# Widening 128-column products to 256 columns, and moving some loads and splits, in a two-layer attention trunk

### What is the reference?

```python
D_MODEL, SEQ, DEC_SEQ, PAST_LEN, FOX_HEADS, MLA_HEADS = 2048, 512, 64, 512, 16, 16
# layer 0, gated forgetting attention: u = rms_norm(x); q, k, v, gate, f = u @ fox_w_in
#   per head of 128: q, k = rms_norm(q), rms_norm(k); F = cumsum(log_sigmoid(f + bias))
#   p = softmax(q @ k.T * scale + F[query] - F[key], causal)
#   x = x + ((p @ v) * gate) @ fox_w_out
# shared by the next layer: compressed latent (512) and rotary key (64) of the stream
# layer 1, latent attention: q from a latent of 512, k and v of each head = latent @ w_ukv
#   p = softmax(q_nope @ k.T + q_rope @ k_rope.T, causal); y = x + ((p @ v) * gate) @ mla_w_out
```

### Which lines change?

The last key tile of `o` in both attentions and `s0` in both attentions now span 256 columns instead of 128. For `o` the buffers of the probabilities are twice as wide, and GpSimd zeroes them once. Two weight units of the first product are no longer loaded between the inputs but behind them and the constants. A load for the second column of a later product moves from the end of the output projection to the start of the next block. `split_o_lo` subtracts a unit in one instruction instead of two, the splits of the output projection's operand in the last head stand at other places on ScalarE, VectorE and GpSimd, and one square root on GpSimd moves.

```diff
--- before.py
+++ after.py
@@ -293,7 +293,6 @@
 
     AHEAD = {0: (1,), 6: (2, 3), 11: (4, 5), 16: (6, 7)}
     FORGET = {1: (0, 1), 2: (2, 3), 3: (4, 5), 4: (6, 7)}
-    WEIGHTS = {3: 2, 5: 3}
     UNITS = KT // UK
 
     def __init__(self, c, K, H, free_at):
@@ -341,8 +340,6 @@
                 G.load(sp, 0, u)
             if u == 1:
                 sp.dma_start(self.wf[:], d["w_f"]).then_inc(self.wf_in.sem, 16)
-            if u in self.WEIGHTS:
-                G.load(sp, 0, self.WEIGHTS[u])
         sp.dma_start(K.ident[:], d["ident"]).then_inc(self.consts.sem, 16)
         for dst, name in K.loads:
             sp.dma_start(dst[:], d[name]).then_inc(self.consts.sem, 16)
@@ -615,7 +612,7 @@
         self.scratch_end = place.cur[0]
 
 
-        self.first = [0, P, 2 * P, 3 * P]
+        self.first = [0, P, 2 * P, 2 * P]
         self.pt = [(place(f"b_pt{j}hi", [P, SEQ - f], F32R), place(f"b_pt{j}lo", [P, SEQ - f], F32R))
                    for j, f in enumerate(self.first)]
         self.ptn = place("b_ptn", [P, TT, 2, NEW], F32R)
@@ -909,7 +906,7 @@
                 op = eng.transpose(b[:, t * P:(t + 1) * P], self.raw[:, t, "qk".index(name), :], K.ident[:, :])
         elif name in ("s0", "s1", "s2", "s3"):
             i = int(name[1])
-            n = (i + 1) * P
+            n = max(i + 1, 2) * P
             self.wait_out_of(eng, g, "q")
             self.wait_out_of(eng, g, "k")
             q = slice(i * P, (i + 1) * P)
@@ -976,7 +973,7 @@
             def body(h, last, g):
 
                 for u in range(U):
-                    if h is not None and not (last and u + R >= U) and not (g is None and u + R in A.WEIGHTS.values()):
+                    if h is not None and not (last and u + R >= U):
                         n = u + R
                         G.load(sp, h + n // U if n >= U else h, n % U)
                     if h is None:
@@ -1031,7 +1028,7 @@
             pool.memset(H.ss[:], 1.0).then_inc(zero.sem, 1)
             pool.memset(H.rs[:], 1.0).then_inc(zero.sem, 1)
             pool.memset(H.half[:], -0.5).then_inc(zero.sem, 1)
-            for x in (H.ptn[:], H.v[:, SM, :, :]):
+            for x in (H.ptn[:], H.v[:, SM, :, :], H.pt[NT - 1][0][:], H.pt[NT - 1][1][:]):
                 pool.memset(x.bitcast(F32), 0.0).then_inc(zero.sem, 1)
             A.pool(pool)
             pool.wait_ge(A.consts.sem, A.n_const)
@@ -1051,7 +1048,7 @@
                 if not (isinstance(g, int) and g == 0):
                     H.var.wait(pool, g, 1)
                     pool.tensor_tensor(H.rstd[:], H.ss[:], H.half[:], ALU.pow).then_inc(H.rst.sem, 1)
-            pool.wait_ge(zero.sem, 6)
+            pool.wait_ge(zero.sem, 8)
             steps(pool, HEADS, lambda g, last: head(g))
 
         @block.scalar
@@ -1136,7 +1133,7 @@
                     H.act_take(act_, h, SM, G)
             A.act_first(act_, G)
             body(0, False, None)
-            act_.wait_ge(zero.sem, 6)
+            act_.wait_ge(zero.sem, 8)
             with act_.Fori(1, HEADS - 1) as h:
                 body(h, False, h - 1)
             body(HEADS - 1, True, HEADS - 2)
@@ -1214,7 +1211,7 @@
             dve.wait_ge(A.gain_in.sem, 16)
             A.dve_first(dve, G)
             body(0, False, None)
-            dve.wait_ge(zero.sem, 6)
+            dve.wait_ge(zero.sem, 8)
             with dve.Fori(1, HEADS - 1) as h:
                 body(h, False, h - 1)
             body(HEADS - 1, True, HEADS - 2)
@@ -1260,7 +1257,7 @@
                             if slot == s:
                                 H.pe_job(pe, g, name)
             body(0, False, None)
-            pe.wait_ge(zero.sem, 6)
+            pe.wait_ge(zero.sem, 8)
             with pe.Fori(1, HEADS - 1) as h:
                 body(h, False, h - 1)
             body(HEADS - 1, True, HEADS - 2)
@@ -1338,8 +1335,7 @@
         hi, lo, smp = self.act
         k = slice(u * UK, (u + 1) * UK)
         eng.wait_ge(self.hi_o.sem, u + 1)
-        for i in range(u * UK, (u + 1) * UK):
-            eng.tensor_tensor(lo[:, i, :], self.o[:, i, 0:SEQ], hi[:, i, :].bitcast(F32), ALU.subtract)
+        eng.tensor_tensor(lo[:, k, :], self.o[:, k, 0:SEQ], hi[:, k, :].bitcast(F32), ALU.subtract)
         eng.tensor_tensor(smp[:, k, NEW:2 * NEW], self.o[:, k, SEQ:SEQ + NEW], smp[:, k, 0:NEW].bitcast(F32),
                           ALU.subtract).then_inc(self.lo_o.sem, 1)
 
@@ -1397,7 +1393,6 @@
         if self.ahead:
             for u in range(3, self.ahead.units):
                 self.ahead.load(sp, 0, u)
-            self.ahead.load(sp, 1, 0)
         F.sp_tail(sp)
 
     def act_(self, act_):
@@ -1796,6 +1791,7 @@
         dve.tensor_tensor(flat(q[:])[:, :, 0:HD], v[:, :, 0:HD], wide_to(e_rstd[:, 0:M], HD), ALU.mult).then_inc(sc.sem, 1)
 
     def sync(sp):
+        Gd.load(sp, 1, 0)
         Gd.load(sp, 1, 1)
         sp.wait_ge(fin.stored.sem, 8 * 16)
         sp.wait_ge(fin.squared.sem, 4 * TT)
@@ -2112,8 +2108,8 @@
     FINAL = ["kp", (0, 0), (0, 1), "s3", "ka", (0, 2), "s2", "new", (0, 3), "s1", "s0", (0, 4), "sa", "sb", (1, 0), (1, 1),
              "p3", (1, 2), "pn", "p2", "p1", (1, 3), (1, 4), (2, 0), "on", "p0", (2, 1), "g", (2, 2), "ont", (2, 3), (2, 4),
              (3, 0), "o", *((u, t) for u in range(3, KT // UK) for t in range(TT) if (u, t) != (3, 0))]
-    LOW_AT = {(2, 4): 4, (3, 3): 5, (4, 3): 6}
-    SPLIT_AT = {"T2": 0, "T6": 1, "T7": 2, (0, 1): 3, (1, 3): 4, (2, 3): 5, (3, 3): 6}
+    LOW_AT = {(0, 4): 4, (1, 3): 5, (2, 1): 6}
+    SPLIT_AT = {"T2": 0, "s0": 1, "sb": 2, "T6": 3, (0, 0): 4, (0, 2): 5, (1, 1): 6}
     JOBS = [n for n in ORDER if n[0] != "T"]
     SPLITS = ["kp", "ka", "new", "p3", "pn", "p2", "p1", "p0", "qn", "qr"]
     HALF = [slice(0, NT), slice(NT, 2 * NT + 1)]
@@ -2574,9 +2570,9 @@
             pool.memset(H.rs[:], 1.0).then_inc(H.zero.sem, 1)
             pool.memset(H.half[:], -0.5).then_inc(H.zero.sem, 1)
             tail.last_e.used.wait(pool, HEADS // 2 - 1, LT)
-            for x in (H.ptn[:], H.v_past[:, NT, :, :], H.nqr[:]):
+            for x in (H.ptn[:], H.v_past[:, NT, :, :], H.nqr[:], H.pt[NT - 1][0][:], H.pt[NT - 1][1][:]):
                 pool.memset(x.bitcast(F32), 0.0).then_inc(H.zero.sem, 1)
-            pool.wait_ge(H.zero.sem, 6)
+            pool.wait_ge(H.zero.sem, 8)
 
             def root(h, half):
                 t = H.HALF[half]
@@ -2584,21 +2580,22 @@
                 pool.tensor_tensor(H.rstd[:, t], H.ss[:, t], H.half[:, t], ALU.pow).then_inc(H.rst.sem, 1)
             for h, pair in enumerate(LAST_TWO):
                 root(h, 0)
-                if h == 1:
-                    tail.root(pool, LAST_TWO[1])
                 root(h, 1)
                 tail.scale(pool, pair)
                 tail.rotate(pool, pair)
+                if h == 0:
+                    tail.root(pool, LAST_TWO[1])
             with pool.Fori(2, HEADS - 1) as h:
                 root(h, 0)
                 root(h, 1)
             root(HEADS - 1, 0)
             H.kv_done.wait(pool, HEADS - 1, 2)
+            for u in (0, 1):
+                proj.split_o_lo(pool, u)
             H.scaled.wait(pool, HEADS - 2, 1)
-            proj.split_o_lo(pool, 0)
+            for u in (2, 3):
+                proj.split_o_lo(pool, u)
             root(HEADS - 1, 1)
-            for u in (1, 2, 3):
-                proj.split_o_lo(pool, u)
             H.new_done.wait(pool, HEADS - 1, 1)
             H.kv_done.wait(pool, HEADS - 1, NT)
             pool.wait_ge(proj.lo_o.sem, U - 1)
@@ -2611,7 +2608,7 @@
                 for name in H.order(h):
                     if isinstance(name, tuple):
                         u, t = name
-                        if t == (2 if u else 0) and u + 1 < U - 1:
+                        if t == 2 and u + 1 < U - 1:
                             G2.make_hi(act_, 0, u + 1)
                         if (u, t) in H.SPLIT_AT:
                             proj.split_o_hi(act_, H.SPLIT_AT[u, t])
@@ -2661,7 +2658,7 @@
             tail.act(act_)
             act_.wait_ge(H.zero.sem, 1)
             body(0, False, None, 0)
-            act_.wait_ge(H.zero.sem, 6)
+            act_.wait_ge(H.zero.sem, 8)
             with act_.Fori(0, HEADS // 2 - 1) as pair:
                 body(pair * 2 + 1, False, pair * 2, 1)
                 body(pair * 2 + 2, False, pair * 2 + 1, 0)
@@ -2679,7 +2676,7 @@
                 for name in H.order(h):
                     if isinstance(name, tuple):
                         u, t = name
-                        if u and t == 2 and u + 1 < U - 1:
+                        if t == (2 if u else 3) and u + 1 < U - 1:
                             G2.make_lo(dve, 0, u + 1)
                         if (u, t) in H.LOW_AT:
                             dve.wait_ge(proj.lo_o.sem, H.LOW_AT[u, t])
@@ -2697,8 +2694,6 @@
                             H.dve_job(dve, g, name, o_all)
                             if name == "p1":
                                 H.dve_scale_gate(dve, g)
```

(6 more changed lines are left out.)

### What does the profiler show before the change?

How to read it: one execution, slowest core, us unless ns; L and a number is a source line. 1 busy time by engine, 2 the same in 40 slices (tenths; PEclk the granted TensorE clock), 3 DMA queues, 4 the chain that set the end, 5 groups by cost and what they waited for, 6 DMA issues and landing times. The chain is left out here.

```text
span 2207.1 us, 33523 instructions
## 1 busy us (share of the span) xinstructions
PE 2193.7 (99%) x11713; PEld 1875.8 (85%) x11713; DVE 1116.1 (51%) x2657; ACT 953.9 (43%) x2226; POOL 231.2 (10%) x249
## 2 busy tenths in 40 slices
PE   9999999999999999999999999999999999999999
PEld 6888888888888888888888988888899999998887
DVE  6545554445555445555224244444477777765232
ACT  5444444444444444453223433344455566664111
POOL 0100000000000000000000001332150000012000
PEclk9999999999999999999999999999999999999999
DMA  5333333333323333334432333434321211112542
GB/s 180 104 103 109 101 101 94 104 106 108 95 89 109 101 101 105 108 102 124 153 103 83 109 101 99 135 118 135 121 99 48 62 48 56 48 62 69 172 128 92
DMA packets 108756, 225.27 MB, mean 102 GB/s; under 512 B 10721, under 2 KB 49889, under 8 KB 108561
## 3 DMA queue, kind: packets, MB, share of 16 engines
q1 hardware_dynamic: 108688, 224.35, 32.4%
HBM read 191.42 MB, written 32.89 MB: 102 GB/s over the span
## 5 line engine op out<-in xcount | busy, mean ns | idle before, releaser
L213 PE MATMUL bank<-b_whi,x_hi 128*128 128x512 f32 x1016 | 401.8, 395 | 0.9 <-DVE b_wlo L196 0.9
L213 PE MATMUL bank<-b_whi,x_lo 128*128 128x512 f32 x1016 | 396.5, 390 | 0.0
L213 PE MATMUL bank<-b_wlo,x_hi 128*128 128x512 f32 x1016 | 396.4, 390 | 0.0
L196 DVE SCALAR_TENSOR_TENSOR b_wlo<-b_raw,g_fox,b_whi 128x512 fp32r<-128x512 f32 x254 | 179.0, 744 | 135.7 <-ACT b_whi L183 135.1
L183 ACT ACTIVATE b_whi<-b_raw,g_fox 128x512 fp32r<-128x512 f32 x254 | 169.1, 714 | 151.3 <-PE bank L213 133.9
L213 PEld LDWEIGHTS bank<-b_whi,x_lo 128*128 128x128 f32 x1016 | 190.7, 188 | 41.0
L213 PEld LDWEIGHTS bank<-b_whi,x_hi 128*128 128x128 f32 x1016 | 190.9, 188 | 37.3 <-DVE b_wlo L196 1.1
L213 PEld LDWEIGHTS bank<-b_wlo,x_hi 128*128 128x128 f32 x1016 | 190.9, 188 | 35.3
L213 PE MATMUL bank<-m_whi,x_hi 128*128 128x512 f32 x320 | 125.0, 391 | 0.0
L213 PE MATMUL bank<-m_wlo,x_hi 128*128 128x512 f32 x320 | 124.6, 389 | 0.0
L213 PE MATMUL bank<-m_whi,x_lo 128*128 128x512 f32 x320 | 124.6, 389 | 0.0
(11 more groups left out here) (505 smaller groups left out, 5105.0 us busy)
## 6 DMA issues: line engine op xcount, KB each, us to landing
b_raw<-w_fox SPq DMA_DIRECT2D x127, 512.0 KB, 3.5
m_raw<-w_mla SPq DMA_DIRECT2D x40, 512.0 KB, 3.5
c_raw<-w_out SPq DMA_DIRECT2D x32, 512.0 KB, 3.5
g_raw<-w_out SPq DMA_DIRECT2D x32, 512.0 KB, 3.4
f_raw<-w_ukv SPq DMA_DIRECT2D x16, 512.0 KB, 3.7
queries<-e_q SPq DMA_DIRECT2D x16, 480.0 KB, 4.1
f_q<-queries SPq DMA_DIRECT2D x16, 480.0 KB, 3.4
e_raw<-w_uq SPq DMA_DIRECT2D x32, 192.0 KB, 2.7
```

What stands on the lines that cost most here:

```text
L196: op = eng.scalar_tensor_tensor(lo[:, k, :], raw[:, k, :], self.gain[:, K:K + 1], hi32[:, k, :], ALU.mult, ALU.subtract)
L213: op = eng.matmul(out, a, w[:, k, :], start=(first and k == 0 and i == 0), stop=(last and k == self.kk - 1 and i == len(pairs) - 1))
```

### How long did it take before?

| what | value |
|---|---|
| median of 3 executions | 2209.05 us (2209.01 to 2210.51) |
| profiled execution, its own time | 2209.05 us |
| span of its trace | 2207.1 us |
| TensorE busy | 2193.7 us (99%) |
| weight loads busy (overlap the products) | 1875.8 us (85%) |
| VectorE busy | 1116.1 us (51%) |
| ScalarE busy | 953.9 us (43%) |
| GpSimd busy | 231.2 us (10%) |
| mean granted TensorE clock | 1.0 of full speed |

### What was expected?

The prediction took TensorE to bound the kernel everywhere. It summed +1.5 us for the width, +0.5 for the first loads and -0.5 for waits ended by earlier splits to 2210.5 us, range 2207 to 2214.

### What happened to the run time?

Change in run time: +0.53%.

The changed kernel takes 2221.11 us (2219.62 to 2221.78) against 2209.03 us for the kernel before (2208.49 to 2210.51), six executions each: a ratio of 1.0053, 95% interval 1.004 to 1.0066, slower by 12.1 us. The profiled execution took 2221.89 us, with a span of 2219.8 us. Both streams hold the same 11713 products, and TensorE is busy for 4.7 us more (2198.4 against 2193.7 us), while its span grew by 12.7 us: most of the loss is waiting.

A forecast was written before the change was run, and what follows sets the result against it.

The forecast's parts named there:

- TensorE bounds the kernel everywhere: Whole kernel: a change pays only through TensorE's own instructions, or by making or ending a wait; longest wait 5.4 us.
- The price of width: s0 and last part of o, both attentions: 256 instead of 128 columns adds 1.0 us plus some 0.5 us, +1.5 us.
- The first loads: Kernel start: weights of unit 2, split from 18.72 us and used at 22.30 us, may land about then; 0 to 1 us lost.
- The moved root: Last head: the GpSimd root of 1984.63 us may move back some 3 us, which the interleaved tiles should cover.
- The splits of the last head: Last head: the earlier splits can end at most 2 us of waits; entered in the sum as -0.5 us.
- The other side named in the forecast: Narrow products cost more than starts show, wider stream better: 0.03 us for 14 products in 16 heads, 2202 us; faster 0.07.

### Why was the prediction wrong?

**Main cause.** The change is slower because its moves of loads, splits and one root each let TensorE wait at a seam between stages, where it had not waited before. With all moves and without the wider products the kernel still lost 9.5 us of the 12.1 us; the wider products alone cost 1.8 us. Alone, the moved loads cost 4.0 us, the moved root 3.3 us, the moved splits 2.8 us. The forecast put all of this together at about nothing (0.5 us for the loads, 0.5 us gained by the splits): that is the step that failed. The forecast was 2210.5 us, +1.5 us, and the measured time is 2221.11 us.

**"TensorE bounds the kernel everywhere": right, and it was used the wrong way round.** TensorE was busy for 99% of the span, with waits of little more than 1 us behind the first. The forecast took from this that only its own instructions matter. But at the seams between stages some operands had little in hand: the weights of unit 2 had landed 3.4 us before ScalarE took them, and the split of the probabilities at the start of the second MLA head was ready 0.06 us before TensorE went on. A later operand there is a new wait, and what was in hand had to be read, move by move.

**The price of width: right in kind, too small.** The forecast read it from starts around two groups, 0.02 us for three products, and summed to 1.5 us. The width alone measured +1.8 us, and 2.5 us by the drift of the starts (some 0.07 us a head in the first attention, 0.09 us in the second). That a 128-column product of this kind costs nearly as much as a 256-column one holds: s0 with its two followers takes 0.58 us at 256 columns and took 0.57 us at 128. Averaged over the first attention with the width alone, the products of the two widened groups of a head start their followers 0.13 us later in all (nearly all of it at the first product of each group), and the other products of the head give half of it back. What is left is some 0.03 us a group, not 0.02 us.

**The first loads: this step failed by its size.** The forecast had the weights of unit 2 landing about when ScalarE wanted them, 0 to 1 us lost. It took no account of when the load would be issued. SyncE issues the transfers one after the other, and the load was now issued at 15.24 us instead of 9.67 us, behind fifteen others of 0.4 to 1.2 us each. ScalarE waited 3.4 us for it, TensorE 2.1 us, and the step is 2.4 us of delay.

**The load of the next column: left out.** The sum had no term for it. It now waits for the block boundary, lands for a split at 1233.7 us, and costs 1.4 us in the differences of the starts.

**The moved root: the wrong one was examined.** The forecast looked at the root of the keys in the last head, behind two splits, and said that it would be covered; it was, as VectorE does not wait for it there. The other root that the change moves, 3.54 us long, was named nowhere. It now stands ahead of a root of 1.0 us that VectorE needs for the keys; ScalarE waits for those keys before it splits the probabilities that TensorE takes next, and TensorE waits 2.1 us. With this one move alone the kernel takes 2213.27 us against 2209.98 us.

**The splits of the last head: this step failed.** The forecast had them end up to 2 us of waits. With them moved alone two waits did shrink (1.1 to 0.5 us, and 0.8 us to none), but three opened (1.5, 0.9 and 0.4 us), and the kernel took 2.8 us more. The longest came because two splits of 1.3 us stand on ScalarE ahead of the small split that TensorE needs for the transposes of the probabilities. The one of 0.9 us came from a moved item that the forecast did not name: VectorE's low part of the projection's second weight unit, 1.23 us, now stands ahead of a row maximum of the scores.

**The clock: not foreseen.** The traces of the changed kernel and of its variants hold eleven such new waits of 1.5 to 2.9 us; at the end of five of them, or shortly behind, TensorE's granted clock fell from full (2.4 GHz) to half (1.2 GHz) for a short stretch, and at the other six it did not. In the changed kernel the wait of 2.1 us at the moved root was worth 3.5 us of delay in this way; over the five stretches the delay behind the wait was 1.1 to 1.7 us. With the loads moved alone, six executions at a mean clock of 1.000 took 2212.55 to 2213.69 us and five at 0.999 took 2214.97 to 2215.66 us; how much of that gap is the clock and how much a longer wait was not traced. The Trainium skill ("TensorE: Matmul & The Clock Gate", What's actually happening) says that a monitor sets the clock by how busy the array has been of late; the trace agrees, with 0.91 us of work in the 3 us around the wait that came ahead of the fall. Why the clock fell behind some of these waits and not behind others stays open. The strongest rival cause of the loss, that the wider products bring the clock down, fell: without them the stretch is still there, and with them alone the clock stays full in all eleven executions.

**The other side named in the forecast** was that wider products stream better, at 2202 us. Nothing of it was seen.

### What carries over to other kernels?

Where one engine is 99% busy, price each move of work on another engine by the operand that it delays: follow that engine's own queue from the moved item to the next thing the full engine waits for, and compare with the slack the rows show there. Order small, urgent items ahead of long ones that nobody waits for yet, loads behind one issuing queue included, where the number of issues counts as well as the bytes. List every moved line of a diff with its duration before summing: of those left out here the load cost 1.4 us, the root 3.3 us and the split of the weights 1.0 us. And a wait of 2 us can bring 1.1 to 1.7 us more by the clock.

### What did the runs show of the hardware that was not expected?

- The half-clock stretch came behind five of eleven new waits of 1.5 to 2.9 us, and put what followed 1.1 to 1.7 us later. By their mean clock, executions of the same kernel differ in it (0.999 in 5 of 11 with the loads moved alone, 1.000 in the others). Putting the root back took away one such stretch, and in the profiled execution two others appeared, from 25.7 and 1988.4 us on, behind waits of 2.9 and 1.5 us.
- VectorE seems to have been held up by GpSimd. With the splits moved, an addition of 64x1 elements that took 0.15 us before took 1.60 us, and ended when GpSimd's subtraction of 128x1024 elements ended (1980.29 and 1980.27 us). The Trainium skill ("SBUF — State Buffer", Who interferes with whom) says that these two engines share a port pair that is an exclusive lock; the trace agrees. Here f_pt3hi on ScalarE came later still, at 1980.67 us, so it wasn't shown to cost time.
- A product of 128 columns in this format starts its follower hardly sooner than one of 256 does (0.11 to 0.12 against 0.12 us), but for the first of a group (0.05 to 0.06 us). As the other products of a head give half of that back, a group of three costs only some 0.03 us less at half the width.
